# Casting the down projection's weights from DRAM to DRAM during the head of a decoder-layer kernel

### Which function is being tuned?

```python
m = jnp.concatenate([attn, rec], axis=-1) @ w_out[l]
x = x + rms_norm(m, mix_post_norm[l])
c = memory_cross_attention(rms_norm(x, ca_pre_norm[l]), mem_n, ca_wq[l], ca_wk[l], ca_wv[l], ca_wo[l])
x = x + rms_norm(c, ca_post_norm[l])
h = rms_norm(x, ffn_pre_norm[l])
u = h @ w_up                         # 1024 x 5632
u = causal_conv_width_3(u) + conv_b
gate, val = jnp.split(u, 2, axis=-1)
y = (gelu(gate) * val) @ w_down      # 2816 x 1024
x = x + rms_norm(y, ffn_post_norm[l])
```

### Which lines change?

The 22 slots of the down projection are cast by eleven GpSimd transfers straight from `wslots` to `wb`, two slots each; they stand as the steps CAST.0 to CAST.10 in FIRST. The first uses of these slots are then fetched from `wb` by SyncE like every later one, after a wait for all eleven casts, and are not stored. FIRST and SECOND are new orders throughout; PERIOD and LAST are as before. The three rows of FIRST and of SECOND below show the manner.

```diff
+CASTS = [SLOTS["dn0_0"] + i for i in range(0, NPAIR, 2)]
+PRECAST = {i + a for i in CASTS for a in (0, 1)}
...
 FIRST = """
...
+    MT.0 PF.1.0 PF.1.1 PF.1.2 PF.1.3 PK.0.1 PI.1.3 PN.2.2 PK.0.2 PU.0.1 PT.2.0 MT.1 PN.2.3 PI.2.0 CAST.0 PT.2.1
+    CK.0 PT.2.2 PT.2.3 PN.3.0 PN.3.1 PN.3.2 PF.2.0 PF.2.1 PK.1.0 PU.0.2 PI.2.1 PK.1.1 PF.2.2 PF.2.3 PK.1.2
+    PU.1.0 PI.2.2 PK.1.3 PN.3.3 PU.1.1 CK.1 PU.1.2 PI.2.3 CAST.1 PT.3.0 PU.1.3 CK.2 CK.3 PK.2.0 PU.2.0 PT.3.1
...
+    PK.7.1 F+1 F+2 PK.7.2 PU.7.0 F+3 PU.7.1 PK.7.3 CAST.4 QH+0 PU.7.2 PRa-0 QH+1 PU.7.3 QH+2 QH+3 CAST.5 GH+0
...
+    T2+2 XL.1.0 C3+0.1 XL.1.1 T2+3 C1+1.0 C1+1.1 C2+2 N3+0 CAST.10 C2+3 N3+1 XL.1.2 T3+0 C3+1.0 T3+1 XL.1.3
+    C3+1.1 N3+2 N3+3 T3+2 T3+3
 """
 SECOND = """
...
+    ROLL+ V-21 VH-43 V-43 W+1.0 T2+1 D-0.0 D-0.1 C1+0.0 D-0.2 C1+0.1 D-0.3 D-0.4 G-20 C2+0 D-0.5 C2+1 G-21 W+1.1
+    D-0.6 C3+0.0 C3+0.1 D-0.7 N2+2 N2+3 D-0.8 D-0.9 T2+2 D-0.10 T2+3 N3+0 DE-0.0 DE-0.1 DE-0.2 DE-0.3 N3+1
...
 """
...
     def cast_on_the_way(j):
...
-        return i < ONCE or (i >= SLOTS["qh0"] and name not in stream[:j])
+        return i < ONCE or (i >= SLOTS["qh0"] and i not in PRECAST and name not in stream[:j])
...
     def gpsimd(e):
...
+        def cast(n):
+            i = CASTS[n]
+            e.dma_start(out=wb[i:i + 2], in_=ws[i:i + 2]).then_inc(precast.sem, precast.up("all", 16))
...
     def sync(e):
...
                 if i < SLOTS["qh0"]:
                     W.wait_ge(pwkept, "all")
+                elif i in PRECAST:
+                    W.wait_ge(precast, "all")
                 else:
                     k = stream.index(name)
                     W.wait_ge(back[k % RING], k)
```

More of the change, by code:

```diff
@@ L223 @@
 FIRST = """
[L224 to L243, removed]
@@ L244 @@
-    C3+1.0 T3+0 N3+1 C3+1.1 XL.1.2 N3+2 T3+1 N3+3 T3+2 T3+3 XL.1.3
+    PN.0.0 PN.0.1 PN.0.2 PT.0.0 PT.0.1 PT.0.2 PF.0.0 PF.0.1 PF.0.2 PF.0.3 PN.1.0 PN.1.1 PKV PI.0.0 PI.0.1 PI.0.2
+    PT.1.0 PN.1.2 PN.1.3 PI.1.0 PT.1.1 PI.1.1 PT.1.2 PK.0.0 PI.1.2 MN.0 PT.1.3 PU.0.0 PN.2.0 KEEP MN.1 PN.2.1
+    MT.0 PF.1.0 PF.1.1 PF.1.2 PF.1.3 PK.0.1 PI.1.3 PN.2.2 PK.0.2 PU.0.1 PT.2.0 MT.1 PN.2.3 PI.2.0 CAST.0 PT.2.1
+    CK.0 PT.2.2 PT.2.3 PN.3.0 PN.3.1 PN.3.2 PF.2.0 PF.2.1 PK.1.0 PU.0.2 PI.2.1 PK.1.1 PF.2.2 PF.2.3 PK.1.2
@@ new lines @@
+    PU.1.0 PI.2.2 PK.1.3 PN.3.3 PU.1.1 CK.1 PU.1.2 PI.2.3 CAST.1 PT.3.0 PU.1.3 CK.2 CK.3 PK.2.0 PU.2.0 PT.3.1
+    PT.3.2 PI.3.0 PT.3.3 CK.4 PN.4.0 PK.2.1 PF.3.0 PI.3.1 PK.2.2 PF.3.1 PF.3.2 PU.2.1 CK.5 PF.3.3 PN.4.1 PI.3.2
+    CAST.2 PK.2.3 PU.2.2 PI.3.3 PU.2.3 PN.4.2 CK.6 PK.3.0 PT.4.0 PT.4.1 PN.4.3 PU.3.0 PI.4.0 CK.7 PT.4.2 CV.0
+    PN.5.0 CV.1 PT.4.3 PN.5.1 PI.4.1 PF.4.0 PK.3.1 PF.4.1 CV.2 PK.3.2 PI.4.2 PF.4.2 PU.3.1 PF.4.3 PK.3.3 CV.3
+    PI.4.3 PT.5.0 PT.5.1 PN.5.2 CAST.3 PN.5.3 CV.4 PT.5.2 PU.3.2 PN.6.0 PI.5.0 PU.3.3 CV.5 PT.5.3 PF.5.0 PF.5.1
@@ new lines @@
+    PK.4.0 PF.5.2 PF.5.3 CV.6 PK.4.1 PK.4.2 PU.4.0 PU.4.1 PN.6.1 PI.5.1 PU.4.2 PK.4.3 PN.6.2 CV.7 PI.5.2 PK.5.0
+    PU.4.3 PI.5.3 PT.6.0 PN.6.3 PK.5.1 AF.0 PT.6.1 PN.7.0 PI.6.0 PI.6.1 PT.6.2 PU.5.0 PK.5.2 PT.6.3 PU.5.1
+    PN.7.1 PN.7.2 PI.6.2 PF.6.0 PF.6.1 AF.1 PF.6.2 PF.6.3 PU.5.2 AF.2 PK.5.3 PI.6.3 PT.7.0 PT.7.1 PN.7.3 AF.3
+    PU.5.3 PT.7.2 PI.7.0 PT.7.3 PK.6.0 N1-0 PF.7.0 PF.7.1 PU.6.0 PK.6.1 PI.7.1 PF.7.2 PU.6.1 PF.7.3 PK.6.2
+    PI.7.2 PK.6.3 N1+0 PI.7.3 PU.6.2 T1-0 BF.0 PU.6.3 PK.7.0 N1+1 BF.1 T1+0 N1+2 T1+1 N1+3 BF.2 T1+2 T1+3 F+0
@@ new lines @@
+    PK.7.1 F+1 F+2 PK.7.2 PU.7.0 F+3 PU.7.1 PK.7.3 CAST.4 QH+0 PU.7.2 PRa-0 QH+1 PU.7.3 QH+2 QH+3 CAST.5 GH+0
+    GH+1 GH+2 GH+3 PRa-1 YI IV-0 IV+0 PRb-0 PRb-1 IV+1 IV+2 PRa+0 IV+3 Q+0 Q+1 PRb+0 Q+2 Q+3 H1-0 K+ H2-0 HA-0
+    PRa+1 S1-0.0 BF.3 S1-0.1 H3-0 H4-0 PRb+1 SD-0 S1+0.0 S2-0 H1+0 S1+0.1 SD+0 HA+0 H2+0 S2+0 HA+1 CAST.6 S1+1.0
+    S1+1.1 H3+0 H4+0 W-0.0 W-0.1 SD+1 S1+2.0 S2+1 H1+1 S1+2.1 H2+1 SD+2 H3+1 N2-0 CAST.7 H1+2 H4+1 T2-0 S2+2
+    HA+2 S1+3.0 H2+2 W+0.0 W+0.1 H1+3 N2+0 C1-0.0 C1-0.1 S1+3.1 H2+3 C2-0 H3+2 H4+2 C3-0.0 HA+3 N2+1 C3-0.1 T2+0
@@ L245 @@
+    SD+3 H3+3 S2+3 N3-0 T2+1 H4+3 T3-0 ROLL+ C1+0.0 C1+0.1 C2+0 CAST.8 W+1.0 C2+1 W+1.1 N2+2 C3+0.0 CAST.9 N2+3
+    T2+2 XL.1.0 C3+0.1 XL.1.1 T2+3 C1+1.0 C1+1.1 C2+2 N3+0 CAST.10 C2+3 N3+1 XL.1.2 T3+0 C3+1.0 T3+1 XL.1.3
+    C3+1.1 N3+2 N3+3 T3+2 T3+3
 """
 SECOND = """
-    U-0 N1+0 N1+1 U-22 U-1 U-23 VH-0 V-0 VH-22 V-22 U-2 VH-1 N1+2 U-24 VH-23 V-1 VH-2 T1+0 V-23 U-3 V-2 U-25
-    VH-24 U-4 VH-3 V-24 V-3 U-26 VH-25 N1+3 VH-4 G-2 T1+1 U-5 VH-26 U-27 V-25 V-4 V-26 T1+2 VH-5 V-5 U-6 VH-27
-    VH-6 T1+3 V-27 U-28 V-6 U-7 G-5 VH-28 F+0 VH-7 F+1 F+2 V-28 PRa+0 F+3 QH+0 U-29 U-8 VH-29 VH-8 QH+1 PRa+1
@@ L251 @@
[L251 to L260, removed]
@@ L261 @@
-    D-1.8 D-1.9 T3+1 D-1.10 DE-1.0 DE-1.1 T3+2 DE-1.2 DE-1.3 FP- FX-0 FX-1 T3+3 FX-2 FX-3
+    N1+0 U-0 T1+0 VH-0 N1+1 U-22 U-1 V-0 VH-22 VH-1 U-23 U-2 VH-23 V-22 T1+1 V-1 V-23 VH-2 U-24 V-2 N1+2 U-3
+    VH-24 U-25 V-24 VH-3 T1+2 VH-25 U-4 N1+3 U-26 VH-4 V-3 VH-26 T1+3 U-5 V-25 G-2 V-4 V-26 VH-5 U-27 F+0 VH-27
+    V-5 U-6 U-28 VH-6 V-27 VH-28 F+1 F+2 F+3 PRa+0 QH+0 QH+1 U-7 QH+2 VH-7 V-6 QH+3 V-28 GH+0 PRb+0 GH+1 GH+2
+    U-29 V-7 GH+3 VH-29 U-8 PRa+1 IV+0 IV+1 VH-8 U-30 PRb+1 VH-30 V-29 IV+2 G-5 IV+3 V-8 HA+0 U-9 VH-9 V-30 U-31
@@ new lines @@
+    Q+0 U-10 VH-31 V-9 G-8 Q+1 VH-10 H1+0 HA+1 H1+1 U-32 H2+0 Q+2 V-31 VH-32 Q+3 H3+0 H4+0 V-10 U-11 K+ U-33
+    VH-11 VH-33 S1+0.0 HA+2 H1+2 U-12 V-32 VH-12 S1+0.1 H1+3 H2+1 SD+0 V-11 H3+1 S2+0 U-34 U-13 V-33 VH-34 VH-13
+    V-12 V-34 U-35 U-14 V-13 VH-35 G-11 U-36 V-35 VH-14 VH-36 H4+1 U-15 U-37 VH-15 V-14 HA+3 U-16 V-36 VH-37
+    S1+1.0 S1+1.1 VH-16 V-15 SD+1 S2+1 U-38 H2+2 VH-38 U-17 V-37 V-16 VH-17 G-14 W+0.0 U-39 VH-39 U-18 V-38
+    VH-18 S1+2.0 U-40 V-17 S1+2.1 V-39 SD+2 H2+3 VH-40 W+0.1 U-19 VH-19 H3+2 V-18 N2+0 U-41 V-40 VH-41 H4+2 S2+2
@@ new lines @@
+    G-17 U-20 S1+3.0 U-42 VH-20 V-19 S1+3.1 VH-42 H3+3 V-41 T2+0 H4+3 V-20 SD+3 U-21 S2+3 N2+1 U-43 V-42 VH-21
+    ROLL+ V-21 VH-43 V-43 W+1.0 T2+1 D-0.0 D-0.1 C1+0.0 D-0.2 C1+0.1 D-0.3 D-0.4 G-20 C2+0 D-0.5 C2+1 G-21 W+1.1
+    D-0.6 C3+0.0 C3+0.1 D-0.7 N2+2 N2+3 D-0.8 D-0.9 T2+2 D-0.10 T2+3 N3+0 DE-0.0 DE-0.1 DE-0.2 DE-0.3 N3+1
+    C1+1.0 D-1.0 T3+0 D-1.1 C1+1.1 D-1.2 D-1.3 C2+2 D-1.4 C2+3 D-1.5 T3+1 D-1.6 C3+1.0 D-1.7 C3+1.1 D-1.8 D-1.9
+    N3+2 D-1.10 DE-1.0 DE-1.1 DE-1.2 DE-1.3 T3+2 FP- FX-0 FX-1 N3+3 FX-2 T3+3 FX-3
@@ L436, in build_program @@
     folded = Signal(nc, es, "folded_stored")
+    precast = Signal(nc, es, "ffn_weights_cast")
     win = [Signal(nc, es, f"weights_in{i}") for i in range(RING)]
@@ L445, in build_program @@
     pool = Signal(nc, es, "gpsimd_wrote")
-    signals = [cin, masks_in, memin, pregain, memgain, postgain, maingain, pwf, pwin, pwkept, folded, *win, *cwin, *back, *xin, *xout, mm, act, dve, pool]
+    signals = [cin, masks_in, memin, pregain, memgain, postgain, maingain, pwf, pwin, pwkept, folded, precast, *win, *cwin, *back, *xin, *xout, mm, act, dve, pool]
     for s in signals:
@@ L1540, in gpsimd @@
         mine = fetches(True)
-        does = {"ROLL": roll, "PRb": prb, "COR": corr, "V": v_, "G": gelu, "FX": fx, "VH": vh}
+        does = {"ROLL": roll, "PRb": prb, "COR": corr, "V": v_, "G": gelu, "FX": fx, "VH": vh, "CAST": cast}
         for i, s in enumerate(steps):
```

### What does the profiler show before the change?

One profiled execution on the slowest core, in us unless ns is written; L12 is line 12 of the kernel. 1 busy time (PEld: TensorE's weight loads), 2 busy tenths in 40 slices (PEclk: granted clock), 3 DMA queues, 4 the chain that ended last, 5 costly groups with the idle time before them and its releaser, 6 DMA issues.

```text
span 2360.4 us, 34505 instructions; the slowest of 8 cores (2342.9 to 2360.4 us)
## 1 busy us (share of the span) xinstructions
PE 2076.0 (88%) x11478; PEld 980.2 (42%) x11478; DVE 1480.9 (63%) x2133; ACT 1385.2 (59%) x3183; POOL 430.6 (18%) x920
## 2 busy tenths in 40 slices
PE   4988887689877799989998999799989998999896
PEld 2544433244333344434443444344434443444442
DVE  4767165566634677577757675667566766676682
ACT  4677464466633576457745774478447844685461
POOL 1000000054320211021101220122102210131141
PEclk8999988799999899989999999899989998999998
DMA  9943575668677544654465546544654466455653
GB/s 210 233 117 99 117 188 182 175 148 173 152 179 193 178 143 150 202 171 143 141 200 188 148 136 202 183 143 130 204 193 138 135 189 199 127 152 182 191 152 107
DMA packets 198064, 389.02 MB, mean 165 GB/s; under 512 B 22274, under 2 KB 22530, under 8 KB 197892
## 3 DMA queue, kind: packets, MB, share of 16 engines
q1 hardware_dynamic: 174180, 336.31, 46.7%
q0 software_dynamic: 23712, 50.51, 11.1%
HBM read 374.32 MB, written 46.14 MB: 178 GB/s over the span
## 4 chain that ended last, share of the span: by engine, by line
PE 62%; DMA 12%; DVE 12%; ACT 9%; issue 3%; SPq 1%; POOL 1%; DVEq 0%; POOLq 0%; ACTq 0%
PE ubank L559 21%; PE fbank L559 15%; PE fbank L793 12%; PE ubank L846 9%; DMA wb<-t_ring 6%; ACT t_junk L875 3%; DMA t_X<-xm 2%; PE tbank L568 2%; DVE t_hr L1184 1%; DVE t_X L1361 1%; DMA t_aT<-wslots 1%; DMA t_ring<-wslots 1%; DVE t_cbuf L1427 1%; DVE t_cbuf L1424 1%; DMA t_ring<-wb 1%
## 5 line engine op out<-in xcount | busy, mean ns | idle before, releaser
L559 PE MATMUL ubank<-t_hTf,t_ring 128*128 128x512 bf16 (+1 forms) x2944 | 700.0, 390 | 24.1 <-DVE t_hTf L1172 11.4
L559 PEld LDWEIGHTS ubank<-t_hTf,t_ring 128*128 128x128 bf16 x2944 | 285.6, 101 | 370.4 <-issue 60.9
L1424 DVE SCALAR_TENSOR_TENSOR t_cbuf<-ubank,t_vecs,t_cbuf 128x511 f32<-128x511 f32 x352 | 262.0, 744 | 149.3 <-ACT t_uh L894 149.3
L894 ACT ACTIVATE t_cbuf<-ubank,t_vecs 128x512 f32<-128x512 f32 (+1 forms) x384 | 282.4, 753 | 105.6 <-POOL t_cor L1491 58.3
L846 PE MATMUL ubank<-t_ring,t_aT 128*128 128x512 bf16 x1408 | 324.2, 380 | 9.3 <-DMA t_ring<-wslots 5.9
L793 PE MATMUL fbank<-t_ring,t_hTc 128*128 128x512 bf16 x1056 | 252.6, 393 | 45.0 <-DVE t_hTc L1172 21.4
L1427 DVE SCALAR_TENSOR_TENSOR t_cbuf<-ubank,t_vecs,t_cbuf 128x510 f32<-128x510 f32 x352 | 263.4, 748 | 12.4
L559 PE MATMUL fbank<-t_hT,t_ring 128*128 128x512 bf16 x1088 | 249.2, 379 | 1.6 <-DMA t_ring<-wb 1.0
L1520 POOL TENSOR_TENSOR t_aT<-t_cbuf 128x512 bf16<-128x512 f32 x176 | 223.5, 1297 | 147.9 <-ACT t_cbuf L1136 147.9
L568 PE MATMUL tbank<-t_ident,t_hr 128*128 128x128 bf16 x1320 | 114.0, 236 | 122.6 <-DVE t_hr L1184 43.7
L1509 POOL TENSOR_TENSOR t_cbuf<-t_cbuf,t_cor 128x2 f32<-128x2 f32 x352 | 77.9, 223 | 760.7 <-DVE t_cbuf L1427 758.3
(11 more groups left out here) (202 smaller groups left out, 2747.3 us busy)
## 6 DMA issues: line engine op xcount, KB each, us to landing
t_ring<-wb SPq DMA_DIRECT2D x1026, 256.0 KB, 3.0
t_ring<-wslots POOLq DMA_DIRECT2D x118, 256.0 KB, 6.6
wb<-t_ring SPq DMA_DIRECT2D x86, 256.0 KB, 5.1
t_X<-xm SPq DMA_DIRECT2D x33, 512.0 KB, 5.1
out<-t_X POOLq DMA_DIRECT2D x32, 512.0 KB, 3.3
t_X<-xp SPq DMA_DIRECT2D x31, 512.0 KB, 14.2
wb<-t_cbuf SPq DMA_DIRECT2D x4, 1024.0 KB, 10.7
t_gain<-gains SPq DMA_DIRECT2D x6, 512.0 KB, 13.7
```

The source lines that it names most:

```text
L559: m = e.matmul(o, l, r, start=i == 0, stop=i == len(pairs) - 1)
L894: e.activation(out=o, in_=bank, func=func, **kw)._wait_ge(*W.due(mm, key)).then_inc(act.sem, act.up(done))
L1424: e.scalar_tensor_tensor(cc[:, 1:512], o[:, 0:511], vecs[:, V_CW + 44 + c:V_CW + 44 + c + 1], cc[:, 1:512], ALU.mult, ALU.add)._wait_ge(*W ...
```

### What were the times without the change?

| | us |
|---|---|
| median of 3 runs | 2376.99 (2371.13 to 2621.8) |
| profiled execution | 2362.16 |
| its span, slowest core (8 cores: 2342.9 to 2360.4) | 2360.4 |
| TensorE matmul busy | 2076.0 (88%) |
| VectorE busy | 1480.9 (63%) |
| ScalarE busy | 1385.2 (59%) |
| GpSimd busy | 430.6 (18%) |
| stores `wb<-t_ring` on the chain that ended last | 6% of the span |

### What did the forecast say?

The prediction took the first down projection to be bound by a chain of waits through the ring's stores. Its sum was 2377 - 30 - 5 + 8 = 2350 us, leaned 3 us lower to 2347 us, range 2322 to 2381 us.

### What happened to the run time?

The kernel now needs 1.1% less time.

The changed kernel takes 2341.96 us (median of four runs, 2340.08 to 2346.09). Its ratio to the kernel before is 0.9886, 95% interval 0.9867 to 0.9906, which is 22 to 32 us of 2374. The profiled execution spans 2338.5 us on its slowest core (before: 2360.4). Executions in which one die ran at a clearly lower granted clock are left out of every ratio.

What follows compares the result with a forecast made beforehand.

Steps and rivals of the forecast that it cites:

- The main cause: First period's first down projection: the chain of waits runs through ring stores; the change removes 22 ring casts and 22 stores.
- The two terms for it: First down projection: 30 us off for its matmuls, 106 against 76 us, and 5 us off for the cast that opens it.
- The price in the head: Head: casts share a queue with fetches of weights the head multiplies, so some come later; 8 us added, a guess.
- The new orders I count as nothing: FIRST and SECOND: the new orders of steps were given no effect on the time.
- The last 3 us: Second period: fewer transfers let its rows arrive sooner; the forecast leaned 3 us lower, from 2350 to 2347 us.
- The other side: Busy part of the head: six or seven casts each hold a waiting fetch 8 to 13 us, 60 us and more, about 2400.

### Why was the prediction right, and where its sum was right for another reason?

The forecast was 2347 us with a range of 2322 to 2381; measured was 2341.96 us, a ratio of 0.9886 (0.9867 to 0.9906). The mechanism of the gain was forecast; that its terms add up so closely is in part luck.

**The main cause is the one forecast.** The first down projection no longer waits for casts into the ring and for stores from it. With nothing changed but that these 22 slots were read from already stored bf16 slots, without casts or stores and in the old orders, the next period started at 735.0 us and not at 766.8: 31.8 us. That the stores are the larger part is read from the chains of waits before (45.3 to 74.8 us of stores on the eight cores, at most 13.3 us of ring casts); no run removes one without the other.

**The two terms for it came out near 35 us by luck.** The forecast took off 30 us for the length of the down projection, 106 against 76 us, and 5 us for the cast that it said opens it, landing at 659.7 us. The down projection does not begin there. On that core (core 4) its first matmul starts 6.6 us earlier, and it takes 113.3 us:

```profile
L846 PE MATMUL ubank<-t_ring,t_aT x176: 376/379/631, 653.1 to 766.4; 128*128 128x512 bf16 x176
```

What was counted as a wait ahead of it was a wait inside it. In the old orders the length fell by 29.8 us, from 113.0 to 83.2 and not from 106 to 76; why it stays above 76 is open. The opening, from the up projection's last halo matmul to the first matmul of the down projection, fell from 9.0 to 6.9 us. With the changed kernel's orders the length falls to 75.4 us, 37.6 us less than before.

**The price in the head was sized right and explained wrongly.** The forecast added 8 us, because the casts share a queue with the fetches that the head multiplies, and it held the stretch from 300 us on, where the DMA engines were fullest, for the dangerous one. It called the 8 us a guess, and the guess was lucky. The changed kernel pays 9.9 us at the conv step, the start of the first up projection, against the same orders without casts (479.3 and 469.4 us). But the five casts behind 300 us cost nothing: from the last matmul of the front's halo projections to the conv step it is 167.5 us with them and 167.6 without. At that matmul the kernel with casts is already 10.0 us behind (311.8 and 301.8 us, means over the cores), and at the recurrence's last state matmul, 40 us before, it is 0.8 us behind. The loss is one store, on SyncE's queue and not on GpSimd's, where no fetch was issued for 31 us behind the two casts in question (core 6). The store was issued 2 us after these casts, took 13.38 us on the slowest core and 9.4 to 14.9 over all, and the chain of waits ran through it. With these two casts issued 59 us earlier it took 3.98 us, although they themselves took 13.0 and 18.2 us there, and the conv step started at 468.0 us.

The Trainium skill's page "DMA: Bandwidth & Descriptors", section "Issuing engines are not separate DMA queues", says that transfers started by different engines run on the same 16 DMA engines and interleave. The trace agrees, with 13.38 us beside the casts and 3.98 without. The page's section "Queues, rings and completion order" says that each engine takes turns between its queues, a whole packet at a time. In the eight cores' traces the store landed 1.0 to 2.8 us after the second cast, so it was served about last. The trace fits turns of a packet: on core 6 the two casts went as 32 packets of 32 KB, up to 16 in flight at once, at 2.4 to 5.4 us each, and of the 288 packets on SyncE's queue, at most 2 KB each, 256 started only after the last of those. No run varies the packets, so this is a reading of the trace and not a test.

**"The new orders I count as nothing" was wrong in kind.** Alone, with the weights cast into the ring and stored as before, they gain nothing (ratio 1.0053, 1.0013 to 1.0092; on the four cores with an undisturbed clock the next period starts at 768.6 us, before at 768.3). Without any casts they start the next period 5.0 us later than the old ones (740.0 and 735.0 us): the down projection is 7.5 us shorter, the stretch from the conv step's start to it 8.3 us longer, and the rest lies in the head and behind the down projection. With the casts they start it 4.5 us earlier (749.3 and 753.8). In the old orders the eleven casts cost 18.8 us, in the new ones 9.3: the old head was 7.6 us late at the recurrence's last state matmul, the new one 0.8. So, with the casts beside the same steps in both lists, the orders are worth half the casts' price, and nothing by themselves. Other places for the casts in the old orders were not tried.

**The last 3 us, for the rows of the second period arriving sooner, did not come.** From the next period's first matmul to the end both kernels take 1584 us. The 5 us by which the forecast was too high are smaller than what one execution's cores differ by (2327.3 to 2338.5 us), and are not put down to a term.

**The other side** was about 2400 us, if six or seven casts each held a waiting fetch for their full 8 to 13 us. Two casts together held one store that the path waited for, about 10 us longer than without them.

The profiles account for 17.5 us in the mean over the cores and for 21.9 us on the slowest; the ratio says 22 to 32. The profiled execution of the kernel before, 2362.16 us, was shorter than every run of it in the ratio (2366.65 to 2376.99), so the profiles show less of the gain than the runs.

### What carries over to other kernels?

A weight that is cast into its working place, used, and stored from there binds the place to the store; when the uses follow each other quickly, casting from DRAM to DRAM earlier takes both transfers out of the tight stretch (here 31.8 us). What such early transfers cost depended here on whether a store or fetch that somebody waits for was issued within their 10 to 15 us, more than on the stretch's mean DMA share: five casts in a stretch with a share of 0.76 cost nothing, and two casts at the wrong moment cost 10 us. A transfer that waits for nothing is issued as early as its engine gets to it (two casts eight steps apart in the list were issued 0.5 us apart), so its place in the list has to be read from the trace.

### What did the runs show of the hardware that was not expected?

A store of 256 KB on SyncE's queue, which lands in 3 to 5 us without casts, landed behind two casts of 512 KB output that GpSimd had issued 2 us before, on every one of eight cores (9.4 to 14.9 us). These two casts went as 32 packets of 32 KB, 2.4 to 5.4 us each (core 6). The first cast of the kernel, issued at 42.6 us, when the DMA share was above 0.9, took 33.1 us to land, and the next three, issued from 103.5 to 156.8 us, 6.1 to 9.3 us. The matmuls of the first down projection took up to 631 ns before and 379 ns throughout after (core 6), while the granted clock from 650 to 740 us, a mean over the two levels of 1.2 and 2.4 GHz, rose from 0.93 to 1.00 as TensorE's busy time in it rose from 69.73 to 84.34 us.
